# Unsplit f32 operands in every product of a two-layer attention, SSM and MLP kernel

**Profiler page.** The page is one execution under the profiler, slowest core; times in us unless marked ns, Lnnn a source line. Parts: engine busy times, 40 slices in busy tenths (PEclk is TensorE's granted clock), DMA queues, the critical chain, the costliest instruction groups (busy, mean ns, idle before and its releaser), DMA issues.

```text
span 443.0 us, 5558 instructions; the slowest of 8 cores (439.3 to 443.0 us)
## 1 busy us (share of the span) xinstructions
PE 395.8 (89%) x2042; PEld 266.0 (60%) x2042; DVE 255.6 (58%) x412; ACT 205.6 (46%) x339; POOL 63.6 (14%) x61
## 2 busy tenths in 40 slices
PE   3999997999999899999999999999999976767673
PEld 3898765888887677888888787874334311111110
DVE  2757988479977949999998897773002100000001
ACT  4745285244568649877886978751103100001000
POOL 0005068223207630200000000100000000000000
PEclk9999997999999999999999999999999999998998
DMA  7968598131479999999999999999999999999991
GB/s 223 314 218 254 181 286 283 47 84 60 143 215 325 330 274 286 329 339 302 291 320 329 342 316 317 336 319 311 325 332 330 332 324 320 340 308 311 332 316 50
DMA packets 35053, 121.75 MB, mean 275 GB/s; under 512 B 4305, under 2 KB 5457, under 8 KB 34897
## 3 DMA queue, kind: packets, MB, share of 16 engines
q1 hardware_dynamic: 35026, 121.40, 86.5%
HBM read 121.12 MB, written 0.26 MB: 274 GB/s over the span
## 4 chain that ended last, share of the span: by engine, by line
PE 55%; issue 23%; DVE 15%; DMA 3%; ACT 2%; SPq 0%; POOLq 0%; POOL 0%; DVEq 0%; ACTq 0%
PE ps L1500 9%; PE ps L1501 9%; PE ps L1502 9%; PE ps L1493 7%; DVE conv_acc L1024 2%; DVE low L877 2%; PE ps L1348 2%; PE ps L1350 1%; PE ps L1349 1%; DMA xT<-in_x_cols 1%; PE ps L1464 1%; DMA raw<-in_stream 1%; PE ps L1366 1%; PE ps L1484 1%; PE ps L1337 1%
## 5 line engine op out<-in xcount | busy, mean ns | idle before, releaser
L877 DVE TENSOR_TENSOR low<-raw,whi 128x1024 fp32r<-128x1024 f32 x96 | 112.9, 1232 | 14.4 <-ACT whi L459 14.3
L459 ACT ACTIVATE whi<-raw 128x1024 fp32r<-128x1024 f32 x113 | 113.3, 1058 | 16.8 <-PE ps L1339 7.9
L1493 PE MATMUL ps<-raw,y_own 128*64 128x512 f32 x240 | 60.2, 618 | 14.6 <-DMA raw<-in_stream 12.3
L1500 PE MATMUL ps<-whi,yhi 128*128 128x512 f32 x136 | 55.5, 408 | 1.6 <-DVE ylo L1057 0.7
L1502 PE MATMUL ps<-whi,ylo 128*128 128x512 f32 x136 | 53.8, 395 | 0.0
L1501 PE MATMUL ps<-low,yhi 128*128 128x512 f32 x136 | 53.7, 395 | 0.0
L782 POOL TENSOR_TENSOR low<-raw,whi 128x1024 fp32r<-128x1024 f32 x17 | 40.9, 2425 | 45.0 <-ACT whi L459 45.0
L1493 PEld LDWEIGHTS ps<-raw,y_own 128*64 128x64 f32 x240 | 14.7, 137 | 52.5 <-DMA raw<-in_stream 31.1
L773 POOL TENSOR_TENSOR rst<-stat,half 128x1 f32<-128x1 f32 x9 | 6.8, 784 | 249.5 <-DVE stat L1207 125.1
L1268 DVE SCALAR_TENSOR_TENSOR prod<-ps,rst,act_out 128x256 f32<-128x256 f32 x5 | 2.4, 484 | 53.8 <-ACT act_out L720 53.8
L1493 PE MATMUL ps<-raw,hid_own 128*64 128x512 f32 x88 | 23.8, 611 | 10.5 <-DMA raw<-in_stream 10.2
(11 more groups left out here) (283 smaller groups left out, 667.2 us busy)
## 6 DMA issues: line engine op xcount, KB each, us to landing
raw<-in_stream SPq DMA_DIRECT2D x219, 512.0 KB, 18.7
xT<-in_x_cols SPq DMA_DIRECT2D x4, 512.0 KB, 10.0
lnw_bc<-in_ln_w SPq DMA_DIRECT2D x1, 1024.0 KB, 15.9
rows_gained<-in_gains SPq DMA_DIRECT2D x2, 512.0 KB, 16.9
h<-in_x SPq DMA_DIRECT2D x1, 512.0 KB, 10.2
ws<-in_w_s SPq DMA_DIRECT2D x1, 512.0 KB, 13.6
rows_gained<-in_gains SPq DMA_DIRECT2D x4, 128.0 KB, 16.0
pad<-in_key_pad SPq DMA_DIRECT2D x1, 256.0 KB, 16.5
```

The costliest lines, as they stand in the source:

```text
L459: nc.scalar.activation(whi[:, PLACE[k] % W_SLOTS, :], raw_tiles[raw_slot(k)][:], ACT.Copy).then_inc(hi_done, 1)
L877: V_.tensor_tensor(low_tiles[raw_slot(k)][:], raw_tiles[raw_slot(k)][:], whi[:, s, :].bitcast(f32), ALU.subtract).then_inc(lo_done, 1)
L1493: last = T.matmul(ps[HALF * hf:HALF * hf + HALF, bank, :], operands[hf], raw_tiles[raw_slot(k)][:, 512 * hf:512 * hf + 512], start=first, ...
L1500: T.matmul(o, y[0], w_hi, start=first, stop=False)
```

**Timings so far.**

- time, median (lowest to highest): 446.22 us (446.21 to 454.59)
- profiled execution: time, span of the slowest core: 444.75 us, 443.0 us
- PE, PEld busy: 395.8 us (89%), 266.0 us (60%)
- DVE, ACT, POOL busy: 255.6, 205.6, 63.6 us
- DMA: 121.75 MB, mean 275 GB/s
- chain that ended last: PE 55%, issue 23%, DVE 15%, DMA 3%, ACT 2%

**Reference program.**

```python
for layer in range(DEPTH):                     # two layers
    y = rms_norm(h, gains[0])
    if layer % 2 == 0: y = attn_ssm_mixer(y, ...)   # h @ w_in, attention and Mamba-2, @ w_out
    else:              y = chunked_gmlp(y, ...)     # gelu(h @ w_in), layer norm, token mix, @ w_out
    h = h + rms_norm(y, gains[1])
    y = (silu(rms_norm(h, gains[2]) @ w_gate) * (rms_norm(h, gains[2]) @ w_up)) @ w_down
    h = h + rms_norm(y, gains[3])
```

**Change tried.** All splitting goes: no whi, no low, no second copies of activations, keys, queries and hidden tiles; every product is one f32 matmul. The freed memory becomes slots: the first ring grows from 11 to 24 (its slots for the loaded input move behind unit 19, so that 20 units are issued before the input is used, not 7), the slots over the activations shrink from 8 to 4, those over keys from 4 to 2, and those over the hidden tiles from 3 to 2; all in all 38 slots in place of 32. Scores take 64 partitions of query and key in place of 128 with zero-sum pairs.

```diff
-XT_SLOT = 7
-W_SLOTS = 6
-R_SLOTS = 11
-Y_SLOTS, K_SLOTS, X_SLOTS, F_SLOTS = 8, 2, 3, 2
+R_SLOTS = 24
+XT_SLOT = R_SLOTS - 4
+Y_SLOTS, K_SLOTS, X_SLOTS, F_SLOTS = 4, 1, 3, 2
-HID_SLOTS, HID_TILES = 3, 12
+HID_SLOTS = 2
...
-            def hi(k):
-                if k in DIRECT:
-                    return
-                act.wait_ge(raw_loaded[raw_slot(k)], 16 * raw_count(k))
-                if PLACE[k] >= W_SLOTS:
-                    act.wait_ge(unit_used, SPLIT[PLACE[k] - W_SLOTS] + 1)
-                nc.scalar.activation(whi[:, PLACE[k] % W_SLOTS, :], raw_tiles[raw_slot(k)][:], ACT.Copy).then_inc(hi_done, 1)
...
-            def lo(k):
-                s = PLACE[k] % W_SLOTS
-                dve.wait_ge(hi_done, hi_count(k))
-                V_.tensor_tensor(low_tiles[raw_slot(k)][:], raw_tiles[raw_slot(k)][:], whi[:, s, :].bitcast(f32),
-                                 ALU.subtract).then_inc(lo_done, 1)
...
             def ready(k):
-                if k in DIRECT:
-                    pe.wait_ge(raw_loaded[raw_slot(k)], 16 * raw_count(k))
-                else:
-                    low_wait(pe, k)
+                pe.wait_ge(raw_loaded[raw_slot(k)], 16 * raw_count(k))
...
             def column_unit(k, out_ps, tokens):
                 ready(k)
                 for kt in range(KT):
-                    T.matmul(out_ps, w_hi, y_hi, start=(kt == 0), stop=False)
-                    T.matmul(out_ps, w_hi, y_lo, start=False, stop=False)
-                    last = T.matmul(out_ps, w_lo, y_hi, start=False, stop=(kt == KT - 1))
+                    last = T.matmul(out_ps, part(k, slice(kt * P, kt * P + P)), whole[:, kt, tokens], start=(kt == 0),
+                                    stop=(kt == KT - 1))
...
-                q = (q_odd if e else q_even)[:, hd // 2, :]
-                T.matmul(ps[:, j % 2, :], q, khi[:, g, kind, :], start=True, stop=False)
-                T.matmul(ps[:, j % 2, :], q, klo[:, g, kind, :], start=False, stop=True).then_inc(qk_done, 1)
+                rows_of = slice(64 * e, 64 * e + 64)
+                T.matmul(ps[:, j % 2, :], q_t[rows_of, hd // 2, :], keys[rows_of, g, kind, :], start=True,
+                         stop=True).then_inc(qk_done, 1)
...
-            def full_products(k, o, y, c, first, last_k):
-                w_hi, w_lo = parts(k, c)
-                T.matmul(o, y[0], w_hi, start=first, stop=False)
-                T.matmul(o, y[0], w_lo, start=False, stop=False)
-                return T.matmul(o, y[1], w_hi, start=False, stop=last_k)
+            def product(k, o, y_tile, c, first, last_k):
+                return T.matmul(o, y_tile, part(k, c), start=first, stop=last_k)
```

More of the change, by code:

```diff
@@ L76 @@
 MASKED = 1e33
-C_PAD = N_CMP + N_CMP % 2
 FLOOR = 1e29
[L81 to L94, removed]
 def raw_slot(u):
@@ L119, in build @@
     from concourse import mybir
-    f32, f32r, bf16 = mybir.dt.float32, mybir.dt.float32r, mybir.dt.bfloat16
+    f32, bf16 = mybir.dt.float32, mybir.dt.bfloat16
     ALU = mybir.AluOpType
@@ L166, in build @@
     x_at = 229344 // 4 // 8 * 8 - X_SLOTS * UNIT
-    k_at = x_at - 2 * GROUPS * UNIT
+    k_at = x_at - GROUPS * UNIT
     assert 2 * SEQ == UNIT
-    group_0, group_1 = ([k_at + (GROUPS * part + g) * UNIT for part in range(2)] for g in range(GROUPS))
-    unit_at += group_0 + [x_at + i * UNIT for i in range(X_SLOTS)] + [f_at + i * UNIT for i in range(F_SLOTS)] + group_1
+    unit_at += [k_at] + [x_at + i * UNIT for i in range(X_SLOTS)] + [f_at + i * UNIT for i in range(F_SLOTS)] + [k_at + UNIT]
     sq, sq_sum = at("sq", [P, KT, SEQ], where=f_at), at("sq_sum", [P, SEQ], where=f_at + KT * SEQ)
@@ L228, in build @@
     assert base[0] <= k_at
-    unit_at += [tail_at] + [hid_at + 2 * (FT - HID_TILES) * P + i * UNIT for i in range(HID_SLOTS)]
-    assert 2 * HID_TILES * P == HID_SLOTS * UNIT and unit_at[-HID_SLOTS] >= late_end
+    unit_at += [tail_at] + [hid_at + FT * P + i * UNIT for i in range(HID_SLOTS)]
+    assert unit_at[-HID_SLOTS] >= late_end and unit_at[-1] + UNIT <= base[0]
     raw_tiles = [at(f"raw{i}", [P, UNIT], where=where) for i, where in enumerate(unit_at)]
-    low_tiles = [at(f"low{i}", [P, UNIT], f32r, where=where) for i, where in enumerate(unit_at)]
     ctx = ExitStack()
@@ L406, in _ @@
                     load(U_KC + 1)
-            for u in range(U_VV, U_KS):
+            for u in range(U_VV, XT_SLOT):
                 load(u)
[L409 to L412, removed]
+                if u == U_W1:
+                    sp.dma_start(pad0[:], key_pad[0:1, :].broadcast_to([P, SEQ])).then_inc(pad_loaded, 16)
+            sp.wait_ge(whole_act, KT // 2)
+            sp.wait_ge(whole_dve, KT // 2)
             sp.wait_ge(sq_done, KT)
@@ L474, in whole_high @@
                 act.wait_ge(xt_loaded[kt // 2], 16)
-                nc.scalar.activation(whole_hi[:, kt, :], xT[:, kt, :], ACT.Identity,
-                                     scale=next_gain[:, 3, kt:kt + 1]).then_inc(whole_hi_done, 1)
+                nc.scalar.activation(whole[:, kt, :], xT[:, kt, :], ACT.Identity,
+                                     scale=next_gain[:, 3, kt:kt + 1]).then_inc(whole_act, 1)
             def x_square(kt):
                 nc.scalar.activation(sq[:, kt, :], xT[:, kt, :], ACT.Square).then_inc(sq_done, 1)
[L481 to L488, removed]
+            for kt in range(0, KT, 2):
+                whole_scale(kt)
             for kt in range(KT):
                 x_square(kt)
-            hi(U_KS)
-            hi(U_KS + 1)
             act.wait_ge(unit_used, U_KS)
@@ L532, in _ @@
                 bank, place = q_place(c)
[L533 to L537, removed]
+                for e in range(2):
+                    nc.scalar.mul(q_t[64 * e:64 * e + 64, c, :], ps[64 * e:64 * e + 64, bank, place],
+                                  -HEAD_DIM ** -0.5 * 2.0 ** (2 * c + e + 1)).then_inc(q_out, 1)
             act.wait_ge(unit_used, U_XBC)
             nc.scalar.copy(t1[0:2 * N_CMP, :], ps[64:64 + 2 * N_CMP, B_HID, :]).then_inc(hid_fold, 1)
-            hi(25)
             act.wait_ge(hid_tr, 1)
@@ L638, in boundary @@
                 nc.scalar.activation(unread[0:1, m:m + 1], next_gain[0:1, m, 0:1], (ACT.Silu, ACT.Gelu)[m])
-                for q in range(4):
-                    act.wait_ge(h_tr, 4 * m + q + 1)
+                for n in range(2):
+                    act.wait_ge(h_tr, 4 * m + n + 1)
                     for i in range(2):
[L642 to L645, removed]
+                        kt = 2 * n + i
+                        nc.scalar.activation(y_t[:, kt, :], ps[:, B_NEXT[n], i * P:i * P + P], ACT.Identity,
+                                             scale=next_gain[:, m, kt:kt + 1]).then_inc(y_act, 1)
                 act.wait_ge(h_done, m + 1)
                 square(squares[:], h[:], stat[:, 2 + m, 3:4], hsq_done, m + 1, D_MODEL)
-                hi(k_next + W_SLOTS - 1)
             def own_boundary(m):
@@ L663, in own_boundary, with transposed, chunks @@
                 square(squares[:, 0:512], h[:, 0:512], stat[:, 2 + m, 3:4], hsq_done, m + 1, D_MODEL)
-            def transposed_hi(n):
+            def transposed(n):
                 act.wait_ge(t_tr, n + 1)
-                nc.scalar.copy(hidhi[:, tile_at(n), :],
-                               ps[:, 4 + n % 2, 0:2 * P].rearrange("p (k n) -> p k n", n=P)).then_inc(thi_done, 1)
-            def chunks(numbers, k0, m, fn, width):
+                nc.scalar.copy(hid[:, tile_at(n), :],
+                               ps[:, 4 + n % 2, 0:2 * P].rearrange("p (k n) -> p k n", n=P)).then_inc(tile_done, 1)
+            def chunks(numbers, m, fn, width):
                 for i, n in enumerate(numbers):
-                    k = k0 + 4 * i + W_SLOTS
-                    hi(k)
-                    hi(k + 1)
                     if n in GU0 and i:
-                        transposed_hi(n - 1)
+                        transposed(n - 1)
                     act.wait_ge(unit_used, chunk_end[n])
@@ L735, in own_chunks @@
                 own_transposed(numbers[-1], tile)
-            def rows_hi(k0, n):
-                for r in range(n - 2):
-                    hi(k0 + r + W_SLOTS)
-            rows_hi(U_OUT0, KT)
-            boundary(0, U_GU0)
-            chunks(GU0, U_GU0, 0, ACT.Silu, 256)
-            transposed_hi(GU0[-1])
-            rows_hi(U_DN0, FT)
-            boundary(1, U_V)
-            chunks(V, U_V, 1, ACT.Gelu, 512)
+            boundary(0)
+            chunks(GU0, 0, ACT.Silu, 256)
+            transposed(GU0[-1])
+            boundary(1)
+            chunks(V, 1, ACT.Gelu, 512)
             own_chunks(U, g_own)
@@ L777, in _ @@
                                     ALU.pow).then_inc(rstd_done, 1)
-            def lo(k):
-                pool.wait_ge(hi_done, hi_count(k))
-                nc.gpsimd.tensor_tensor(low_tiles[raw_slot(k)][:], raw_tiles[raw_slot(k)][:],
```

(176 more changed lines are left out.)

149 lines of the change are left out of this document (44 added, 105 removed).

**After the run.** Run time went up by 4.6%.

The changed kernel takes 467.01 us (466.21 to 493.15) against 446.54 us of the kernel before, measured beside it: a ratio of 1.046, 95% interval 1.0435 to 1.0485. It is slower. The span of the profiled execution is 464.5 us, against 443.0.

The account below looks back on a forecast made before the run. TensorE bounds the full-width products, the stream of weights the 64-row products behind them: 302 + 6 + 33 - 7 = 334 us, then 334 + 109 = 443. Forecast no change: 447 us, 438 to 457.

Parts of the forecast that it names:

- The price of a product: Full-width products: 0.86 us for two f32 passes at 512 columns, against 0.68 for three split passes.
- The full-width stretch: OUT0 to V: products add OUT0 +3, GU0 and DN0 +24, V +6, so +33; waits that go, -7 us.
- I take a net +6: Ahead of OUT0: projections and scores add about 27 us of TensorE, some waits leave the chain, net +6 us.
- The last stretch: From the 64-row products to the end: 62 x 1.62 = 100 us, plus 9 from the last landing, 109 us.
- 36 units landed ahead: Before the 64-row products: about 36 of 98 remaining units landed, through six more buffers and a slower consumer.
- The rival: TensorE holds the projections before 153 us all through, most of the 27 us stay: about 460 us; chance of slower 0.19.

Follow-up runs that it names:

- the last four experiments: Changed kernel with three f32r passes everywhere (433.63 us), in projections alone (462.08), in OUT0, GU0, DN0, V alone (450.31); kernel before with f32 products (475.38).

**Why the prediction was wrong.**

The prediction said no change, 447 us (438 to 457), and the kernel took 467.0 against 446.5, 4.6% slower. The main cause of the slowdown is TensorE: a 512-column product takes 0.859 us as one f32 matmul and 0.68 as three f32r passes, and TensorE was the limit up to the end of V. With only the three passes put back into the changed kernel (against a fixed block of weights, no splitting; they started every 0.227 us as before), the median span of cores 4 to 7 fell to 420.9 us, against 439.6 of the kernel before on the same chip. With only the products of the kernel before made f32, its splitting and buffers kept, it took 475.4 against 445.4 us.

The forecast put the first 64-row product at 334 us and the end at 443; on core 6 they came at 345.8 and 463.0. So 12 of the missing 20 us lie ahead of the 64-row products and 8 behind them.

Point by point:

- **The price of a product was right.** The prediction took 0.86 us against 0.68, and 36 products took 30.92 us, 0.859 each. There was some luck in it: the row that it cites, 12 instructions at half the columns in 2.86 us, gives 0.95 when it is doubled. By the Trainium skill, page "FP8 and Floating Point Precision", section "TensorE Precision Notes", a true f32 product goes four times through the array. The time agrees with that: 0.859 us is 4 x 0.215, and one f32r pass started every 0.227; the trace records such a product as two instructions.
- **The full-width stretch was nearly right.** From the first row of OUT0 to the 64-row products it said +33 for the products and -7 for waits that go, +26 in all. It is 171.9 us (173.90 to 345.81 on core 6) against 143.9 (156.23 to 300.14): +28.
- **The step that failed is "I take a net +6" for the part ahead of OUT0.** The prediction had counted 27 us more of TensorE there, and set against it some 11 us of waits that go and an alternation with VectorE's convolutions that would hide 10 more. The first row of OUT0 starts at 173.9 us in place of 156.2: +17.7. TensorE's work ahead of it grew by 23.1 us (142.25 to 165.37), and its idle time shrank by 5.5, not by 21. There was hardly more to win: TensorE had been idle for 14.0 us in all, 8.5 of them are still there, and most of these lie ahead of its first product. Most of the waits that the chain showed ran beside other products of TensorE, and little room was left behind the convolutions: from 100 to 145 us TensorE was busy for 44.05 of 45 us already before the change, and from 32 to 145 us it is now busy without a break. With the three passes put back in the projections alone, its work was 18.0 us less and OUT0 began at 155.4 us, 18.6 earlier.
- **The last stretch was shorter, as said, but not by as much.** It counted on 109 us from the start of the 64-row products to the end, in place of 141; it took 117. The transfers set its length in the kernel before, 42.5 MB at 300 GB/s (121.7 MB less 264 GB/s x 300.1 us). Now 35.6 MB were left (121.7 less 249 x 345.9), at 302 GB/s. The forecast had 36 units landed ahead, which is the second step that failed; these bytes give about 31, if 0.5 MB of what is left are not weights, and at 1.62 us each the five account for the 8 us. What bounds the lead is the number of slots: in the full-width stretch the load queue stood 120 us in waits for a slot (from 175 to 345 us), and a slot holds no landed unit while its transfer is under way (7 us from issue to landing) or TensorE reads it, so 38 slots hardly give 36 landed units. A pause of the loads from 304 to 316 us, in a wait for the residual, was not the cause: with that wait moved behind eight more units, hardly more than one unit more had been loaded by 346 us, and the time was 1.050 of the kernel before, against 1.046. TensorE waited for transfers for only 7.8 us of this stretch and was busy for 101.9 of its 117.1, so it was its limit nearly as much as they were.
- **The rival was the outcome.** The prediction named one other way: about 460 us if TensorE held the projections all through and most of the 27 us stayed. It stood as the less likely way, at 0.19; its mechanism is the measured one, and its figure lacks the longer last stretch.

What the change gave. The 139 us of VectorE, 112 of ScalarE and 45 of GpSimd bought almost nothing. The kernel before with f32 products, and all its splitting, began the 64-row products at 344.1 us, the changed kernel at 345.8. In the full-width stretch the splitting ran beside TensorE, which was busy for 141.9 of 143.9 us; without it and with the same three passes the stretch took 141.0. The larger ring gave more. Compared at equal products, the last stretch shrank from 141.8 to 127.5 us with three passes, and from 125.8 to 117.1 with f32. That the ring and not the missing split work did this is argued from the bytes: at the first 64-row product the kernel before with f32 products had 82.9 MB loaded and the changed kernel 86.1, six units more for six more slots, and six units at 1.62 us come near the 8.7 us of the difference. No run changed the ring alone.

The two parts of the loss add up. Three passes put back in the projections alone were worth about 18 us (463.0 to 445.2, core 6), in the full-width stretch alone 22, in both 39 (463.0 to 424.4). But of the 31 us that the full-width stretch itself became shorter, 9 were given back behind it, where the last stretch grew from 117.1 to 126.4 us, as fewer weights had landed by then (82.8 MB in place of 86.1).

**What to carry to other kernels.**

Price a change of number format in TensorE's time first, per stage. Where TensorE is busy nearly throughout, as it was here for 44 of 45 us ahead of OUT0, treat the stage as bound by it even where the chain of waits shows another engine in turn: a wait on that chain is worth only the idle time that TensorE really has in it. Relief of engines that ran beside TensorE was not worth a quarter more of its time here; buffers helped because a later stretch waited for transfers. The fastest kernel measured here kept the three-pass time and took the buffers (433.6 us against 445.4). It multiplies with a fixed block in place of the weights, so it shows what the time would be and is no solution: a real one needs its low parts, and something must write and hold them.

**What the hardware showed beyond expectation.**

A score product (query times keys) of the changed kernel has 64 partitions in place of 128, one f32 matmul in place of two f32r passes. Two such scores in a row, on different halves of the partitions, take 0.98 us together; one alone takes 1.05 us, more than the 0.86 of a 128-partition product of the same width. The pieces of the chain, core 7:

```profile
81.25 0.98 PE ps L1258 x4
...
145.02 1.05 PE ps L1258 x2
```

So the pair seems to have run side by side, and a single one pays some 0.2 us extra; where that comes from was not tried. In the kernel before, the two passes of a score took about 0.5 us (from 125.68 to 126.14 us, for one, on core 6). Of the 16 scores 12 stand alone in the changed kernel, so they cost TensorE some 6 us more in all, by estimate: most of what its work ahead of OUT0 grew by beside the projections (23.1 less 18.0 us).

The clock level was not at stake: the changed kernel's cores were granted 0.989 to 0.998 in the profiled execution, the kernel before 0.976 to 0.990, though TensorE is busier now; from 175 to 265 us both had 1.00, the upper of the two levels. On the chip of the last four experiments the granted clock differed from kernel to kernel: cores 0 to 3 had 0.93 to 0.94 in each of the three variants with f32r passes, 0.91 to 0.93 in the kernel before, and 0.973 to 0.979 in the kernel before with f32 products. The format of the passes in hand does not explain it. With f32r passes in the projections alone, core 0 was granted 0.99 up to 155 us, while they ran, and 0.89 from 200 to 300 us, in f32 products; the kernel before with f32 products had 1.00 in that window. The cause stays open.
